# Slots of the gating branch moved between the stages of a hybrid encoder layer on eight cores

**Profiler page.** The page is one execution under the profiler, slowest core; times in us unless marked ns, Lnnn a source line. Parts: engine busy times, 40 slices in busy tenths (PEclk is TensorE's granted clock), DMA queues, the critical chain, the costliest instruction groups (busy, mean ns, idle before and its releaser), DMA issues.

```text
span 1285.3 us, 17195 instructions; the slowest of 8 cores (1273.0 to 1285.3 us)
## 1 busy us (share of the span) xinstructions
PE 1121.2 (87%) x5372; PEld 489.5 (38%) x5372; DVE 504.2 (39%) x760; ACT 632.0 (49%) x960; POOL 135.0 (11%) x127
## 2 busy tenths in 40 slices
PE   3477978778877688777999999999999999999997
PEld 1133434332323232233444444444444444444443
DVE  3798534434543366664434438650110020021012
ACT  3896744635564556664222227885046116414610
POOL 0389710000000000101011100000000000000000
PEclk9999988888997789997999999999999999999999
DMA  9439654625546565637993726565134215314301
GB/s 215 148 80 216 118 162 89 157 54 136 147 107 192 169 164 149 118 114 153 174 144 53 106 42 237 206 223 186 66 131 155 75 66 184 112 66 148 132 17 49
DMA packets 110582, 169.00 MB, mean 131 GB/s; under 512 B 23131, under 2 KB 72509, under 8 KB 109183
## 3 DMA queue, kind: packets, MB, share of 16 engines
q1 hardware_dynamic: 61904, 132.25, 31.4%
q0 software_dynamic: 48592, 35.66, 19.7%
HBM read 159.49 MB, written 54.53 MB: 167 GB/s over the span
## 4 chain that ended last, share of the span: by engine, by line
PE 71%; ACT 8%; DVE 8%; issue 7%; DMA 4%; SPq 1%; DVEq 0%; ACTq 0%
PE ps L878 17%; PE ps L863 17%; PE ps L622 6%; DVE arena L1191 5%; PE ps L826 4%; PE ps L830 4%; PE ps L816 2%; PE ps L820 2%; PE ps L841 2%; ACT arena L907 2%; ACT arena L1032 2%; PE ps L736 2%; PE ps L737 2%; DVE arena L1188 1%; PE ps L689 1%
## 5 line engine op out<-in xcount | busy, mean ns | idle before, releaser
L863 PE MATMUL ps<-arena 128*128 128x512 bf16 x1024 | 225.4, 379 | 3.1 <-ACT arena L1141 1.9
L878 PE MATMUL ps<-arena 128*128 128x512 bf16 x1024 | 221.7, 379 | 0.0
L1188 DVE TENSOR_TENSOR arena<-ps,arena 128x1024 bf16<-128x1024 f32 (+1 forms) x128 | 122.5, 957 | 203.8 <-ACT arena L907 103.5
L907 ACT ACTIVATE arena<-ps 128x512 bf16<-128x512 f32 (+1 forms) x208 | 124.1, 597 | 139.0 <-PE ps L826 88.5
L1200 DVE RECIPROCAL stats<-stats 128x1 f32<-128x1 f32 (+2 forms) x58 | 9.4, 161 | 394.2 <-ACT stats L907 394.1
L878 PEld LDWEIGHTS ps<-arena 128*128 128x128 bf16 x1024 | 100.2, 98 | 120.8
L863 PEld LDWEIGHTS ps<-arena 128*128 128x128 bf16 x1024 | 99.4, 98 | 122.0 <-issue 4.9
L910 ACT ACTIVATE tabj<-ps 128x1024 bf16<-128x1024 f32 x32 | 32.8, 1024 | 210.3 <-PE ps L878 198.1
L622 PE MATMUL ps<-arena 128*128 128x512 bf16 x384 | 103.6, 420 | 10.4 <-DVE arena L1191 6.4
L907 ACT ACTIVATE ps<-ps 128x512 f32<-128x512 f32 x128 | 74.7, 583 | 47.3 <-PE ps L863 46.9
L471 POOL TENSOR_TENSOR arena<-arena 128x512 f32<-128x512 f32 x64 | 87.6, 1369 | 66.4 <-ACT arena L907 59.4
(11 more groups left out here) (137 smaller groups left out, 1329.9 us busy)
## 6 DMA issues: line engine op xcount, KB each, us to landing
arena<-wff_bf_scratch SPq DMA_DIRECT2D x64, 512.0 KB, 3.5
arena<-x SPq DMA_DIRECT2D x32, 512.0 KB, 15.2
dk<-arena SPq DMA_DIRECT2D x32, 256.0 KB, 2.8
wff_bf_scratch<-w_ff POOLq DMA_DIRECT2D x16, 512.0 KB, 6.7
arena<-dk SPq DMA_DIRECT2D x32, 256.0 KB, 5.0
dz<-arena SPq DMA_DIRECT2D x32, 256.0 KB, 2.4
arena<-dz SPq DMA_DIRECT2D x32, 256.0 KB, 4.1
bd<-arena SPq DMA_DIRECT2D x32, 256.0 KB, 2.6
```

The costliest lines, as they stand in the source:

```text
L863: m = pe.matmul(psb(ff1_bank(tb, f)), w1b[n % 3][:, k, (f % 2) * 128:(f % 2) * 128 + 128], hnT[:, k, tb * 512:(tb + 1) * 512], start=(k == ...
L878: m = pe.matmul(psb(2 * s + half), fT[:, f, q * 128:(q + 1) * 128], wff2[:, f, half * 512:(half + 1) * 512], start=(f == 0), stop=(f == 31))
L907: return ac.activation(out=o, in_=in_, func=func, bias=bias, scale=scale)
L1188: return ve.tensor_tensor(out=o, in0=a, in1=b, op=op)
```

**Old kernel.**

- median of 3 runs: 1301.39 us (1293.66 to 1385.13)
- profiled execution: 1286.87 us, span of the slowest core 1285.3 us
- spans of the cores: 1273.0 to 1285.3 us
- busy share: PE, DVE, ACT, POOL: 87%, 39%, 49%, 11%
- chain that ended last: PE 71%, ACT 8%, DVE 8%, issue 7%, DMA 4%
- mean granted clock of core 5: 0.958

**Reference program.**

```python
def spatial_gating(z, v_gain, w_s, b_s):            # branch A: z = gelu(p_a)
    u, v = jnp.split(z, 2, axis=-1)
    v = layernorm(v, v_gain)
    vc = v.reshape(bsz, L // CHUNK, CHUNK, A_GROUPS, A_GROUP_DIM)
    s = jnp.einsum('gts,bcsgd->bctgd', w_s, vc) + b_s.T[None, None, :, :, None]
    return u * s.reshape(bsz, L, A_WIDTH)

def hyena_mixer(...):                               # branch B
    x1, x2, v = jnp.split(short_conv(p, conv_w, conv_b), 3, axis=-1)
    z = x1 * bidir_fft_conv(v, filt[:, 0, 0], filt[:, 0, 1], skip[0])   # first result
    z = x2 * bidir_fft_conv(z, filt[:, 1, 0], filt[:, 1, 1], skip[1])   # second result
    return z
```

**Change tried.** The slots are the same 74 and stand in the same order. What differs is where they are woven in. Before, slots 0 to 3 stood in the first turn, 4 to 17 in the first result, 18 to 51 in the second loop, 52 to 55 in the third turn and 56 to 73 in the second result. After, slots 0 to 9 stand in the first turn, 10 to 23 in the first result, 24 to 31 in the second turn, 32 to 65 in the second loop and 66 to 73 in the third turn; none stands in the second result. PE, ACT and DVE are changed alike; PE's part is shown.

```diff
+G_A, G_B, G_C, G_D = 10, 24, 32, 66
+G_END = 74
...
             def first_result():
                 pe.wait_ge(lp_ea, 32)
-                for t in range(4):
+                for t in range(G_A):
                     gate_slot(t)
                 for n2 in range(18):
...
-                    if n2 < 14:
-                        gate_slot(4 + n2)
+                    if n2 < G_B - G_A:
+                        gate_slot(G_A + n2)
 
             def second_loop():
+                for t in range(G_B, G_C):
+                    gate_slot(t)
                 pe.wait_ge(st_e, 32)
                 for g in range(34):
                     if g >= 2:
                         loop_inverse(1, g - 2)
                     if g < 32:
                         loop_products(1, g)
-                    gate_slot(18 + g)
+                    gate_slot(G_C + g)
 
             def second_result():
                 pe.wait_ge(lp_eb, 16)
-                for t in range(52, 56):
+                for t in range(G_D, G_END):
                     gate_slot(t)
                 for n2 in range(18):
                     if n2 < 16:
                         inverse_step_two(16 + n2)
-                    gate_slot(56 + n2)
```

**Predicted.** Between about 383 and 598 us no single engine was taken as full; instruction order binds. Minus 14, plus 7 (first turn and first result), plus 5, plus 1 gave about minus 1 us: likeliest 1295 us, within 1282 to 1311.

**Effect.** Run time went up by 0.96%.

The changed kernel takes 1301.76 us (median of 20 runs) against 1292.18 us for the kernel before, timed in turn with it. The ratio is 1.0096, 95% interval 1.0075 to 1.0117: slower by 0.75 to 1.17%, some 10 to 15 us. Executions in which one die ran at a lower clock are left out of the ratios but not of the medians. The profiled execution of the changed kernel took 1300.71 us, its slowest core 1299.2 us.

What follows compares the result with a forecast made beforehand.

Steps and rivals of the forecast that it cites:

- Second result without its 18 slots, minus 14 us: Second result: some 36 us falls to about 22 us, steps paced at about 1.2 us without slots; minus 14 us.
- First turn with slots 4 to 9 added, plus 13 us: First turn: four more projection parts and a second GELU wait move the first inverse step to about 402 us; plus 13.
- First result without two projection parts and its starting wait, minus 6 us: First result, behind the first turn: it loses two projection parts and its starting wait; minus 6 us.
- strongest way to end slower: First result, held by transfers, gives none of 13 us back; second result saves only 10; plus 9 us, about 1305.
- Second turn with eight slots, plus 5 us: Second turn: eight slots bring some 11 us of work and chain against a gap of 6; plus 5 us.
- Second loop, no change: Second loop, between second and third turn: keeps 34 slots and was forecast to stay, 0 us.
- Third turn with the last eight slots, plus 1 us: Third turn: few matmuls but a chain of two products of 1.6 us, in a turn filled already; plus 1 us.

**Why the prediction was right and wrong.**

The forecast was minus 1 us, with 1295 us as the likeliest time; measured were 1301.76 us, 0.96% (0.75 to 1.17%) above the kernel before. The time lies within the forecast range of 1282 to 1311 us, but on the other side of the kernel before. The range was wide for want of a sure time before, not for the change, and luck made the miss look smaller: 1295 us with a change of minus 1 stands for 1296 us before, where 20 runs gave 1292.18. So the time was missed by 7 us and the change by 11 (medians) to 13 us (ratio).

**The main cause.** The three turns through DRAM took about 6.5 to 7.3 us each in the kernel before (a turn runs from the last matmul of a stage to the first that needs the data back), and it had filled the first one already: PE came to the first inverse step 7.3 us after the loop ended, with the data there. The change put 10 instead of 4 slots into the first turn. It grew to 20.3 us, and the first result behind it, which lost two projection parts (half a projection of a block each, 8 matmuls on PE), gave back 1.3 us. With slots 4 to 9 alone put back beside the first result the first turn was 7.3 us again, the first result 51.0 instead of 48.2 us, and the kernel took 1291.83 us (1288.45 us for the kernel before beside it, medians of the executions that the ratio uses), a ratio of 1.0030 (0.9996 to 1.0063) to the kernel before. This one piece is 8.5 us of the loss; without it the change is even within the error.

Point by point:

- *Second result without its 18 slots, minus 14 us.* Right: 33.9 to 19.9 us, minus 14.0, and for the reason given. Before, PE waited 8.3 us there for gating products on DVE (core 5); after, it waited for loads (4.1 us) and for its own products (1.9 us, core 6). On the slowest core, at a granted clock of 0.76, the stage still took 23.2 us.
- *First turn with slots 4 to 9 added, plus 13 us.* Right, and for the reason given: four projection parts, one of them 3.4 us at the lower clock and three 1.7 us each, and two waits for GELU of 2.69 and 1.42 us. Of the wait of 2.69 us, 1.28 us is ACT loading its table. The Trainium skill, page "ScalarE: Activation LUTs", section "What ACT_TABLE_LOAD costs", has the same 1.28 us for the load.
- *First result without two projection parts and its starting wait, minus 6 us.* Wrong, and it is the step that failed: it gave back 1.3 us. The forecast took the parts and the wait as time of the stage, as if the slots set its pace. They did not: on core 0 PE was busy 4.2 us less and the stage was 0.8 us shorter, because PE then waited longer, above all for ACT to copy the results of step one out of PSUM (9.7 instead of 6.3 us). With none of its 14 slots the stage still took 44.6 us instead of 48.2, with PE at a lower clock (0.73). With the two conversions of MLP weights moved away from beside the bare stage too, it fell to 37.4 us, and PE's wait for loads from 11.5 to 3.9 us; about half of that gain came with a higher clock (0.91). So transfers, its own and those conversions, hold a good part of the bare stage. With the slots in place no single wait holds it, and how much of the forecast's 6 us each of them took was not separated. The strongest way to end slower that the forecast named, at 1305 us, had this half right; its other half, that the second result saves only 10 us, did not come true on the median core (14.0) and nearly did on the slowest (11.8).
- *Second turn with eight slots, plus 5 us.* Measured plus 6.5: the step is right and the term a little small. With the turn empty it was 6.4 us again.
- *Second loop, no change.* Wrong, it was not in the sum: 113.0 to 116.8 us with the same number of slots and of projection parts, and 4.5 to 5.0 us longer at equal time at the lower clock. Some 2.8 us of that come with the filled second turn in front of it: with that turn holding eight slots and the loop holding exactly the slots of the kernel before, it was longer by 2.7 to 2.9 us. ACT enters the loop with work of the turn still to do (in the changed kernel two variances, a table load and a root, a wait of 1.8 us on PE). The remaining 1.9 us, by difference, go with the slots that now stand in the loop, at whose end a transpose stood right behind its gating product (2.7 us). A run that moved the loop on by two slots brought the two waits down to 1.3 and 1.6 us, but it also took two projection parts out of the loop, so its time shows nothing of the cut.
- *Third turn with the last eight slots, plus 1 us.* Measured plus 1.7. It holds for the light slots at the end of the gating only: two projection parts more, added to the kernel before in the third turn alone, cost it 6.3 us and brought the second result 3.5, with a total that did not move clear of the error (ratio 1.0003, 0.9975 to 1.0031).

The two wrong terms were off by 4.7 + 3.8 = 8.5 us, the second turn by 1.5 and the third turn by 0.7: that is the 10.7 us from minus 1 to plus 9.7 us. These are medians over the cores of one execution each; the ratio gives 12.4 us for the slowest core, and in the two profiled executions the slowest cores are 13.9 us apart.

Why the kernel is slower at all, said without the forecast: the three turns grew by 13.0 + 6.5 + 1.7 = 21.2 us, because work that had stood beside other work now stands where only a transfer runs that is shorter than it, and the loop by 3.8 us, mostly behind the filled second turn; only 14.0 us came back from the second result, the one stage that the slots had held, and 1.3 us from the first.

**What to carry to other kernels.**

A gap that waits for a transfer holds only as much filler as the gap is long, measured to the landing, and filler whose pieces wait for each other on three engines is longer than its busy time. Before moving work out of a stage, ask what holds that stage: where PE waits there for loads and evictions, more work in it costs little (six slots 2.8 us here) and the same work in a full gap costs all of itself (13 us). When a repeating pattern is woven into a loop, look at what stands at its two ends and at what the turn in front leaves undone, and count the heavy pieces and not only the slots. And compare a stage of two kernels at equal time at the lower clock.

**What the runs showed of the hardware.**

- Traffic that another queue issues slows the loads of a stage. With two 512 KB conversions on GpSimd's queue beside it, a 256 KB load on SyncE's queue landed after 4.1 us; without them after 3.0 us, and the stage was 7.2 us shorter, about half of it shorter waits and half a higher clock (one execution each). The Trainium skill, page "DMA: Bandwidth & Descriptors", section "Issuing engines are not separate DMA queues", says that transfers run on the same 16 DMA engines and interleave, whichever of the scalar, sync and gpsimd engines started them; that the load is slower beside the conversions agrees with it, but no run shows whether the DMA engines or the memory behind them were what was shared.
- What stands in a turn goes with its clock. On core 0 the first turn had a granted clock of 0.55 with two projection parts and has 0.75 with six, the second 0.63 with none and 0.88 with four. The third turn had 1.00 with two parts (core 5) and has 0.50 with none, busy 2.09 of 8.20 us (core 6). Filling a turn did not bring the full clock at once: in the first turn of the changed kernel PE is busy without a break from 383 to 387 us at 0.50.
- The clock moves one stage by 7%. In the kernel before, the second loop took 108.2 us on a core with 6.0 us of it at the lower clock (1.2 GHz) and 116.0 us on one with 25.1 us, in the same execution and with the same instructions. Over 16 cores of two kernels with this loop, each us at the lower clock goes with 0.39 us more.
- ACT loads a table in 1.28 us, and on the slowest core the load in the first turn began only when the wait for PE's result ended (6.84 us idle before it), though the load itself reads no tile in the trace. So this switch was exposed in full. GELU started 1.30 us after the load did; the page "ScalarE: Activation LUTs" of the Trainium skill, section "What ACT_TABLE_LOAD costs", adds a drain of 1.38 us to each switch, and no row here shows one.
